# Softmax division moved from the probabilities into the matrix that turns them

**Profile.** How to read it: one execution, slowest core, us unless ns; L and a number is a source line. 1 busy time by engine, 2 the same in 40 slices (tenths; PEclk the granted TensorE clock), 3 DMA queues, 4 the chain that set the end, 5 groups by cost and what they waited for, 6 DMA issues and landing times.

```text
span 2841.8 us, 39325 instructions
## 1 busy us (share of the span) xinstructions
PE 2610.8 (92%) x15720; PEld 2235.7 (79%) x15720; DVE 1551.5 (55%) x2304; ACT 1170.6 (41%) x1847; POOL 1207.4 (42%) x1029
## 2 busy tenths in 40 slices
PE   7989999999999999999998865898889988999997
PEld 7989887888897798899887743454667668999997
DVE  2342575332574586635676449866984455543345
ACT  2111354343443344545444442342565744332333
POOL 2212455444465743434656543222222325454454
PEclk9999999999999999999999977899999998999998
DMA  3101222223222222121342213243211122222222
GB/s 130 38 31 46 89 85 86 97 85 101 90 83 93 82 73 77 64 79 62 100 133 76 83 58 97 94 134 113 89 45 60 58 81 95 69 94 92 82 90 82
DMA packets 96097, 235.45 MB, mean 83 GB/s; under 512 B 10442, under 2 KB 31498, under 8 KB 95530
## 3 DMA queue, kind: packets, MB, share of 16 engines
q1 hardware_dynamic: 85344, 210.95, 23.3%
q10 hardware_dynamic: 10570, 21.97, 2.1%
HBM read 219.43 MB, written 13.45 MB: 82 GB/s over the span
## 4 chain that ended last, share of the span: by engine, by line
PE 69%; DVE 15%; ACT 5%; issue 4%; DMA 3%; SPq 2%; POOL 1%; ACTq 0%; DVEq 0%; POOLq 0%
PE PS L628 20%; PE PS L631 20%; PE PS L629 20%; DVE SC L2085 3%; DMA RAW<-in_slabs 2%; POOL WL L1475 1%; DVE m8b L2087 1%; PE PS L819 1%; DVE cvB L1767 1%; PE PS L888 1%; PE PS L800 1%; PE PS L840 1%; SPq L580 1%; DVE m8a L2087 1%; PE PS L872 1%
## 5 line engine op out<-in xcount | busy, mean ns | idle before, releaser
L1475 POOL TENSOR_TENSOR WL<-RAW,WH 128x1024 fp32r<-128x1024 f32 (+2 forms) x400 | 889.8, 2225 | 1512.5 <-ACT WH L1040 1511.9
L628 PE MATMUL PS<-XH,WH 128*128 128x272 f32 (+2 forms) x3312 | 1065.4, 332 | 39.9 <-DVE XL L1689 13.6
L629 PE MATMUL PS<-XL,WH 128*128 128x272 f32 (+2 forms) x3312 | 1048.0, 327 | 0.0
L631 PE MATMUL PS<-XH,WL 128*128 128x272 f32 (+2 forms) x3312 | 876.5, 327 | 0.0
L628 PEld LDWEIGHTS PS<-XH,WH 128*128 128x128 f32 x3312 | 632.8, 191 | 105.5 <-issue 42.5
L1040 ACT ACTIVATE WH<-RAW 128x1024 fp32r<-128x1024 f32 (+2 forms) x400 | 389.0, 973 | 703.6 <-DMA RAW<-in_slabs 684.7
L629 PEld LDWEIGHTS PS<-XL,WH 128*128 128x128 f32 x3312 | 632.6, 191 | 40.3 <-issue 1.0
L631 PEld LDWEIGHTS PS<-XH,WL 128*128 128x128 f32 x3312 | 563.2, 191 | 42.1
L628 PE MATMUL PS<-HH,WH 128*128 128x272 f32 (+1 forms) x880 | 265.2, 316 | 15.2 <-DVE HL L1879 13.8
L629 PE MATMUL PS<-HL,WH 128*128 128x272 f32 (+1 forms) x880 | 262.2, 312 | 0.0
L631 PE MATMUL PS<-HH,WL 128*128 128x272 f32 (+1 forms) x880 | 217.4, 312 | 0.0
(11 more groups left out here) (289 smaller groups left out, 3309.2 us busy)
## 6 DMA issues: line engine op xcount, KB each, us to landing
RAW<-in_slabs SPq DMA_DIRECT2D x272, 512.0 KB, 3.4
RAW<-in_slabs SPq DMA_DIRECT2D x96, 384.0 KB, 3.0
RAW<-in_slabs SPq DMA_DIRECT2D x32, 256.0 KB, 2.6
KP<-in_ck SPq DMA_DIRECT2D x32, 256.0 KB, 3.3
VP<-in_cv SPq DMA_DIRECT2D x32, 256.0 KB, 2.9
xb_rows<-spill ACTq DMA_DIRECT2D x8, 272.0 KB, 4.4
Z<-xb_rows ACTq DMA_DIRECT2D x1, 2176.0 KB, 10.6
out_o_y<-Z ACTq DMA_DIRECT2D x4, 544.0 KB, 2.8
```

The source lines that it names most:

```text
L628: pe.matmul(o, WH[n % 3][:, k, :], hi(k)[:, c], start=first, stop=False)
L629: pe.matmul(o, WH[n % 3][:, k, :], lo(k)[:, c], start=False, stop=False)
L631: mm = pe.matmul(o, WL[n % 3][:, k, :], hi(k)[:, c], start=False, stop=last)
L1475: pool.tensor_tensor(WL[n % 3][:, 0:kc, :], RAW[n % 3][:, 0:kc, :], WH[n % 3][:, 0:kc, :].bitcast(F32), ALU.subtract).then_inc(w_lo, 1)
```

**Old kernel.**

| | before |
|---|---|
| time, median of 3 runs | 2843.43 us (2839.47 to 2843.76) |
| the profiled execution, its own time | 2843.47 us |
| its span in the profile | 2841.8 us |
| TensorE matmul busy (PE) | 2610.8 us, 92% |
| TensorE weight load busy (PEld) | 2235.7 us, 79% |
| VectorE busy (DVE) | 1551.5 us, 55% |
| ScalarE busy (ACT) | 1170.6 us, 41% |
| GpSimd busy (POOL) | 1207.4 us, 42% |
| chain that ended last | PE 69%, DVE 15%, ACT 5%, issue 4%, DMA 3% |

**Reference program.**

```python
def sparse_attend(q, ks, vs, idx, pos_q):
    logits = jnp.einsum('nthd,ntkhd->nthk', q, ks).astype(jnp.float32) * ATT_SCALE
    valid = (idx <= pos_q[None, :, None])[:, :, None, :]
    p = jax.nn.softmax(jnp.where(valid, logits, -jnp.inf), axis=-1).astype(q.dtype)
    return jnp.einsum('nthk,ntkhd->nthd', p, vs)
```

**Modification.** ScalarE no longer multiplies the probabilities of a unit with the reciprocals of their row sums. It multiplies the 128x128 identity with them, which gives a diagonal matrix (two of them, for even and odd units), and TensorE multiplies the undivided probabilities with that diagonal by a plain matmul where it had used its transpose instruction with the identity. So that the two diagonals fit, the two layers share one buffer for the carried columns of the feed-forward's convolution.

```diff
-        (fpar0, fhist, fst, carry0, hfB), fend = region(
+        (fpar0, fhist, fst, hfB), fend = region(
...
-            ("carry0", [P, 2 * FC, 2], F32), ("hfB", [P, WID[1]], F32))
+            ("hfB", [P, WID[1]], F32))
...
-        (csc, identb, m8a, m8b, nmx, psm, prc, rep, fpar1, carry1, carryP), ie = region(
+        (csc, identb, m8a, m8b, nmx, psm, prc, rep, fpar1, carry, carryP, dg0, dg1), ie = region(
...
-                    mm = pe.transpose(PS[:, bank, (t % 4) * P:(t % 4 + 1) * P], probs(e)[:, t * P:(t + 1) * P], ident[:, :])
+                    mm = pe.matmul(PS[:, bank, (t % 4) * P:(t % 4 + 1) * P], probs(e)[:, t * P:(t + 1) * P],
+                                   (dg0, dg1)[e % 2][:, :], start=True, stop=True)
                 mm.then_inc(atp, 1)
...
             def norm_probs(e):
                 act.wait_ge(asum, e + 1)
-                act.activation(probs(e), probs(e), ACT.Copy, scale=prc[:, e % 2:e % 2 + 1]).then_inc(anorm, 1)
+                if e >= 2:
+                    act.wait_ge(atp, e - 1)
+                act.activation((dg0, dg1)[e % 2][:, :], ident[:, :], ACT.Copy, scale=prc[:, e % 2:e % 2 + 1]).then_inc(anorm, 1)
...
-                carry = (carry0, carry1)[layer]
```

More of the change, by code:

```diff
@@ L316, in build @@
         HHA = [at(f"HHA{q}", [P, HALF], F32R, piece(x_off, q) if q < 4 else piece(xl_off, q - 4)) for q in range(NB)]
-        (csc, identb, m8a, m8b, nmx, psm, prc, rep, fpar1, carry1, carryP), ie = region(
+        (csc, identb, m8a, m8b, nmx, psm, prc, rep, fpar1, carry, carryP, dg0, dg1), ie = region(
             max(a_end, q_end), ("csc", [P, 4], F32), ("identb", [P, P], BF16), ("m8a", [P, 8], F32), ("m8b", [P, 8], F32),
             ("nmx", [P, 2], F32), ("psm", [P, 2], F32), ("prc", [P, 2], F32), ("rep", [NS, SEQS, NS], BF16),
-            ("fpar1", [P, 2 * FC, 4], F32), ("carry1", [P, 2 * FC, 2], F32), ("carryP", [P, 4, PH], F32))
+            ("fpar1", [P, 2 * FC, 4], F32), ("carry", [P, 2 * FC, 2], F32), ("carryP", [P, 4, PH], F32), ("dg0", [P, P], F32), ("dg1", [P, P], F32))
         assert ie <= END, (ie, END)
```

**Forecast.** TensorE, busy 92% of the span, was taken to bound the kernel where the change acts. 32 us added, less 8 us hidden and 4 us from ScalarE, gave +20 us: 2863 us, range 2850 to 2879 us.

**After the run.** The kernel now needs 0.51% more time.

The changed kernel took 2855.49 us (median of 5 runs, 2853.6 to 2859.97) against 2843.43 us before. The ratio is 1.0051 with a 95% interval of 1.0039 to 1.0063, so the change costs about 14.5 us (11 to 18 us, the ratio times 2843 us); the two medians alone are 12.1 us apart, inside that interval. The profiled execution has a span of 2853.7 us, 11.9 us above the one of before.

A forecast was written before the change was run, and what follows sets the result against it.

The forecast's parts named there:

- A turn would cost 0.11 us more: All 288 turns: a plain fp32 matmul takes 0.24 us against 0.13 us for a transpose, adding 32 us.
- ScalarE's saved 24.5 us would be worth only about 4 us: Scaling on ScalarE: little is on the path, turns waited 8.3 + 0.2 us for it; perhaps 4 us comes back.
- 8 us of the added TensorE time would be hidden: Later stretch: TensorE work before turns' 19.8 us of waits for VectorE's rest of the previous pair is hidden, 8 us.
- the strongest case for a faster kernel: Nearly all 38 us TensorE idles before turns shortened, VectorE waits included: ends near 2837 us; chance 0.04 (over 0.2% faster).

**Why the prediction was right in direction and range, and where its sum was off.**

A unit of the attention is one head and one block of 128 queries, with one to eight tiles of 128 keys; units run in pairs beside the slabs of 128 columns of the feed-forward. A turn is TensorE's work on one 128x128 tile of probabilities, 288 in all; a pass is one weight load with its matmul. The change made the kernel 14.5 us slower (11 to 18 us). **The main cause is TensorE's second pass: a plain fp32 matmul of 128x128 by 128 columns goes through as two weight loads and two matmuls, where the fp32 transpose is one of each.** Eight turns grew from 1.02 to 1.98 us. With the turns as plain matmuls and nothing else changed, the kernel took 2861.13 us (+20 us); with the whole change but the turn's operands in fp32r, the rounded form of fp32 that the slabs use, a turn is one pass and the kernel took 2840.88 us against 2842.7 us before. The Trainium skill, in "FP8 and Floating Point Precision" (TensorE Precision Notes), counts four passes through the array for true fp32. The trace shows two instruction pairs; within one pair 512 fp32 columns took 641 ns (L872, 64 rows) where 512 fp32r columns took 397 ns (L631, 128 rows), and the 244 ns between them are about what a second run through 512 columns takes (fp32r matmuls of 512 columns follow each other every 0.23 us). So the trace fits two runs in each of the two pairs, four in all, but no run here counts them.

**A turn would cost 0.11 us more, a price read from the existing fp32 matmuls of the same form (32 us in all): right, slightly small.** It measured 0.12 us, 34.6 us in all. The kernel already had that form in another stage, and its row gave the price before anything was run.

**ScalarE's saved 24.5 us would be worth only about 4 us, from shorter waits for the scaling: the size was right, the place is not shown.** With the diagonal made but the turns left as transposes (and so the division left out), the kernel took 2837.18 us, 4.5 us less than before (2.0 to 7.4). ScalarE did have the work taken away; it mostly stood idle instead. Of the 8.5 us that turns had waited for the scaling, 7.4 us stayed in that kernel, and 6.7 us in the changed one, where ScalarE itself stood waiting for VectorE's reciprocal before 27 of its 64 diagonals. So about 1 us of the 4.5 is found where the prediction put it; the waits for copies out of PSUM gave 2.3 us (9.8 to 7.5 us), and the rest isn't traced.

**8 us of the added TensorE time would be hidden in the 19.8 us that turns wait for VectorE: this step failed.** What ends that wait is VectorE's rest of the previous pair, the subtraction that writes XL. After the change the wait is 19.8 us again. The reason is a loop, seen in the changed kernel's waits (who waited for whom: total, times, longest) and on the timelines of its engines:

```profile
PE PS L888 <- DVE XL L2119: 19.8, 5, 4.7
```

```profile
2051.38 1.67 PE L888 MATMUL PS<-dg,PRB 128*128 128x128 f32 x10 [4.03 <-DVE XL L2119]
...
2058.10 1.21 DVE L2089 MAX8 m8b<-SC 128x8 f32<-128x1024 f32 x1
2058.24 0.77 ACT L1275 ACTIVATE PTB<-PS 128x512 f32<-128x512 f32 x2 [4.38 <-PE PS L888]
...
2064.11 1.84 DVE L1767 SCALAR_TENSOR_TENSOR cvA<-extA,fpar,cvA 128x512 f32<-128x512 f32 x1 [4.80 <-ACT cvA L1180]
...
2074.00 0.28 DVE L2119 TENSOR_TENSOR XL<-PS,XH 128x128 fp32r<-128x128 f32 x1
...
2074.43 2.47 PE L888 MATMUL PS<-dg,PRB 128*128 128x128 f32 x10 [3.89 <-DVE XL L2119]
```

TensorE waits 3.2 to 4.7 us in each of five pairs for VectorE, which is in a long row of searches for the largest scores. But before that row VectorE itself had stood still for 4.80 us, waiting for ScalarE's evacuation of a slab (cvA). ScalarE came to that only after copying out the pair's second unit, and for that copy it had waited 4.38 us for TensorE's turns. So TensorE has the stretch from 2051.4 to 2058.2 us, ScalarE the one to 2064.1, VectorE the one to 2074.0, and then TensorE starts on the next pair: each waits for the one before it, once per pair. What TensorE takes longer for its turns delays ScalarE, ScalarE delays VectorE, and VectorE's rest comes later by as much: a turn's extra time is inside the loop. With plain matmuls in units 32 to 47 alone, among which all of these waits lie, the kernel lost 6.5 us (3 to 10) of the 10.6 us that these turns cost TensorE, and the wait stayed at 19.5 us.

**What did hide TensorE's time: its waits for ScalarE's copy of the unit turned just before.** In the kernel before, the turns of a pair's two units stand half a slab apart, and the second unit's waited for ScalarE's copy of the first unit's out of PSUM. TensorE's weight loads for the two and ScalarE's queue between them, in the kernel before:

```profile
2270.01 1.02 PEld L888 LDWEIGHTS PS<-ident,PRB 128*128 128x128 f32 x8
...
2270.94 0.78 ACT L1179 ACTIVATE cvA<-PS,fpar 128x512 f32<-128x512 f32 x1
...
2271.73 1.28 ACT L1187 ACT_TABLE_LOAD   x1
...
2273.56 1.07 ACT L1272 ACTIVATE PTB<-PS 128x512 f32<-128x512 f32 x2
...
2274.74 0.86 PEld L888 LDWEIGHTS PS<-ident,PRB 128*128 128x128 f32 x8 [1.11 <-issue]
```

and the same unit in the changed kernel:

```profile
2262.87 1.98 PEld L888 LDWEIGHTS PS<-dg,PRB 128*128 128x128 f32 x16
...
2263.80 0.77 ACT L1180 ACTIVATE cvA<-PS,fpar 128x512 f32<-128x512 f32 x1
2264.59 1.28 ACT L1188 ACT_TABLE_LOAD   x1
...
2266.42 1.07 ACT L1275 ACTIVATE PTB<-PS 128x512 f32<-128x512 f32 x2
...
2267.60 1.86 PEld L888 LDWEIGHTS PS<-dg,PRB 128*128 128x128 f32 x16 [0.19 <-issue]
```

The copies end 3.69 us after cvA began in both (2274.63 - 2270.94, 2267.49 - 2263.80): ScalarE comes to them through the slab's evacuation, a table load and the gate, and not sooner or later for how long the turns took. So the second unit's turns start 4.73 us after the first's in both kernels, and the extra 0.96 us of the first unit's fits into time that was idle. The idle time of the weight loads before the second unit fell from 1.11 to 0.19 us (the profile labels it issue; the matmul behind it in the kernel before has 0.70 us under the copy), and each pair of eight-tile units, with 2 x 0.96 us of added work, took only 0.95 us longer than in the kernel before. In all, the waits that the profile puts under copies fell by 8.6 us (7.1 + 2.7 to 1.2 us). Most of this is the plain matmuls' doing and not ScalarE's relief: with ScalarE's old work and plain matmuls they fell too, to 3.6 us, while with ScalarE's relief and transposes 7.5 us of 9.8 us stayed.

The sum from measured parts: 20 us for the matmul (34.6 us, of which about 14 us aren't seen) less 4.5 us for ScalarE is 16 us, and 14.5 us were measured for both. The prediction had 32 - 8 - 4 = 20 us, 2863 us; 2855.49 us lies within its range. It hid too little, and in the wrong wait: that some added time would be hidden was right, but that the sum came so near with that term misplaced is luck in part.

Of the 14 us that aren't seen, about 6 us lie in the copy waits of the kernel that had plain matmuls and nothing else changed (9.8 to 3.6 us). Another part may be the clock. The granted clock of a whole run was 0.962 in the mean of that kernel's runs and 0.959 in the mean of 25 runs of the kernel before; among those 25 alone, a straight line through clocks and times gives about 5 us less for 0.003 more. By that estimate the clock is worth some 5 us here, and some 3.5 us (0.961) of the 4 us not seen with plain matmuls in units 32 to 47 alone. No run changed the clock by itself, and why it was higher isn't shown. The rest is smaller waits and scatter (the 20 us stand between 16 and 25), and it isn't settled further.

That the freed ScalarE queue would also shorten the waits for VectorE, the strongest case for a faster kernel, did not happen: with the diagonal made and the turns left as transposes they were 20.5 us.

**What to carry to other kernels.**

Folding a scaling into the identity of a transpose is not free in fp32: here it traded a one-pass transpose for a two-pass matmul. Where TensorE is the bound, expect a gain only if the scaling itself is on the path, or if the operands may be fp32r; here fp32r brought the kernel level with the one before (0 to 6 us faster), and no more. Look for the same operand form elsewhere in the trace and price it by first to last, not by busy time, which overlaps.

A wait hides added work only if what ends it doesn't depend on that work. Follow the releaser's own idle time back, engine by engine: if it waited for you, directly or through a third engine, you are in one loop and every microsecond counts; if its schedule hangs on something earlier, the wait is slack up to its length.

**What the runs showed of the hardware that was not expected.**

The fp32 transpose of a 128x128 tile costs 0.12 us of TensorE's time and the fp32r matmul with a diagonal hardly more (eight in 1.09 us against 1.02 us), while the plain fp32 matmul costs 0.24 us. The Trainium skill, in "TensorE: Matmul & The Clock Gate" (Terms), calls the transpose mode four times faster for fp32; here the measured factor for a whole turn, weight load and all, was about two (1.98 to 1.02 us).

After TensorE had waited some 4 to 5 us for VectorE, the granted clock was low for the work that followed. In the kernel before, too, matmuls of 512 columns took 0.63 us behind a wait of 4.03 us (from 2052.9 us) and 0.39 us some 6 us later. The stretches of the changed kernel ahead of and behind one such wait (columns: window, its length, then busy us of PE, PEld, DVE, ACT and POOL with their instructions, the granted clock, DMA share and GB/s):

```profile
2022.00:2028.40 6.40, 1.75 (x8) 1.09 (x6) 6.40 (x11) 4.31 (x6) 2.48 (x2) 1.00 0.24 82
2028.40:2030.60 2.20, 2.12 (x10) 2.15 (x11) 2.07 (x4) 0.00 (x0) 0.00 (x0) 0.50 0.00 0
2030.60:2033.70 3.10, 3.10 (x13) 2.55 (x13) 3.10 (x4) 0.77 (x2) 0.00 (x0) 0.81 0.02 5
```

TensorE's matmuls had been idle for 4.72 us when its turns started at 2028.48 us, and these ran at 0.50 of full speed, the lower level of 1.2 GHz: ten weight loads took 2.21 us where ten at full speed took 1.31 us (the second unit of the pair at 2056.69 us). So such a wait can cost more than itself, and turns placed right behind it more than their price.
